# Loading one weight matrix in whole 8 KB rows instead of halves, with its matmuls grouped in two places of an unrolled loop

## The edit

A slot of the ring now holds one whole row of a modulation a partition (2048 columns, runs of 8 KB) instead of two half rows, so a modulation takes 16 slots, over two pairs. The copy, the transposes and the bias step are done after every second pair. The strips of a pair stand in two places, four slots at its start and four after the `states` matmuls, instead of five places. The loops over the pairs on all engines are written out instead of run as loops with registers. The number of strip matmuls and the bytes are the same. Not shown: two edits in the shared stage that only follow the new shape of `wa`.

```diff
@@ -353,9 +353,9 @@
 AR = 4
 
 
-def ada_rows(I, c, n):
-
-    return I["w_ada"].rearrange("l (k p) n -> p (l k) n", p=P)[:, 2 * n:2 * n + 2, bass.ds(c * 1024 + 2 * D, 1024)]
+def ada_rows(I, m, k):
+
+    return I["w_ada"].rearrange("l (k p) n -> p (l k) n", p=P)[:, k, m * D:(m + 1) * D]
...
@@ -400,7 +400,7 @@
-        wa = sb(st, "w_ada1", [P, AR, 2, 1024])
+        wa = sb(st, "w_ada1", [P, AR, D])
...
@@ -486,7 +486,7 @@
             pool.wait_ge(S("shift_used"), KC)
             pool.wait_ge(loaded[len(COLS) - 1], 16)
             for n in range(AR):
-                nc.gpsimd.dma_start(wa[:, n], ada_rows(I, 0, n)).then_inc(S(f"adah_loaded{n}"), 16)
+                nc.gpsimd.dma_start(wa[:, n], ada_rows(I, 2, n)).then_inc(S(f"adah_loaded{n}"), 16)
...
@@ -767,24 +766,14 @@
         def _(pool):
             ahead(pool, S, "z_proj", "hT_in", "sT_out", "s1_ready", "y_done", "xtok_in", "x_conv", "fin_out", "y_in", "adah_col")
 
-            def load(c, n):
-                nc.gpsimd.dma_start(wa[:, n % AR], ada_rows(I, c, n)).then_inc(ada_loaded[n % AR], 16)
-
-            for n in range(AR, SLOTS_A):
+            for n in range(AR, PAIRS * SLOTS_A):
                 pool.wait_ge(S("adah_used"), n - AR + 1)
-                load(0, n)
-            with pool.Fori(1, PAIRS) as c:
-                for n in range(SLOTS_A):
-                    pool.wait_ge(S("adah_used"), c * SLOTS_A + (n - AR + 1))
-                    load(c, n)
+                nc.gpsimd.dma_start(wa[:, n % AR], ada_rows(I, 2 + n // KC, n % KC)).then_inc(ada_loaded[n % AR], 16)
 
         def turns(eng, body):
 
-            with eng.Fori(0, HG) as c:
-                body(0, c, True)
-            with eng.Fori(HG, PAIRS - 1) as c:
-                body(1, c, True)
-            body(1, PAIRS - 1, False)
+            for c in range(PAIRS):
+                body(c // HG, c, c + 1 < PAIRS)
 
         @block.sync
         def _(sp):
@@ -840,41 +829,36 @@
 
                 def strips(n):
 
-                    pe.wait_ge(ada_loaded[n % AR], (c * 2 + (n // AR + 1)) * 16)
-                    if n == 0:
-                        pe.wait_ge(S("adah_col"), c + 1)
+                    i = c * SLOTS_A + n
+                    k = i % KC
+                    pe.wait_ge(ada_loaded[i % AR], (i // AR + 1) * 16)
+                    if k == 0:
+                        pe.wait_ge(S("adah_col"), i // KC + 1)
                     for j in range(4):
-                        mm = pe.matmul(ps[4][32 * j:32 * j + 32, :], cond[:, 2 * n + j // 2], wa[:, n % AR, j // 2, j % 2 * 512:(j % 2 + 1) * 512],
-                                       start=(n == 0), stop=(n == SLOTS_A - 1))
+                        mm = pe.matmul(ps[4][32 * j:32 * j + 32, :], cond[:, k], wa[:, i % AR, j * 512:(j + 1) * 512], start=(k == 0), stop=(k == KC - 1))
                     mm.then_inc(S("adah_used"), 1)
 
-                strips(0)
-                strips(1)
-                fed(0, FEED[0])
-                strips(2)
-                strips(3)
-                fed(FEED[0], FEED[2])
+                for n in range(AR):
+                    strips(n)
+                fed(0, FEED[2])
                 pe.wait_ge(S("xc_ready"), c + 1)
                 pe.wait_ge(S("sT_out"), c + 1)
                 for t in range(TILES):
                     mm = pe.transpose(ps[2][:, t * P:(t + 1) * P], xc[:, t * P:(t + 1) * P], C("ident"))
                 mm.then_inc(S("xtok_in"), 1)
-                strips(4)
                 fed(FEED[2], FEED[3])
                 pe.wait_ge(S("xq_ready"), c + 1)
                 pe.wait_ge(S("s1_ready"), c + 1)
                 for k, (d, t) in enumerate(((0, 0), (1, 0), (0, 1), (1, 2))):
                     mm = pe.matmul(ps[5][:, k * P:(k + 1) * P], xq[:, 2 + d, t], Btok[:, bass.ds(g, 1), t], start=True, stop=True)
                 mm.then_inc(S("states_in"), 1)
-                strips(5)
-                fed(FEED[3], FEED[4])
+                for n in range(AR, SLOTS_A):
+                    strips(n)
                 pe.wait_ge(S("s1_ready"), c + 2)
                 for k in range(4):
                     mm = pe.transpose(ps[2][:, k * P:(k + 1) * P], (h0, s1)[k // 2][:, k % 2], C("ident"))
                 mm.then_inc(S("hT_in"), 1)
-                strips(6)
-                strips(7)
-                fed(FEED[4], FEED[5])
+                fed(FEED[3], FEED[5])
                 pe.wait_ge(S("M_ready"), 4 * (c + 1))
                 pe.wait_ge(S("y_done"), c + 1)
                 for t in range(TILES):
@@ -888,10 +872,11 @@
                     at = d * LS + (t - 1) * P
                     mm = pe.matmul(ps[7][:, at:at + P], sT[:, k], Cm[:, bass.ds(g, 1), t * P:(t + 1) * P], start=True, stop=True)
                 mm.then_inc(S("yo_in"), 1)
-                pe.wait_ge(S("adah_row"), c + 1)
-                for i in range(4):
-                    mm = pe.transpose(ps[4][:, i * P:(i + 1) * P], arow[:, i * P:(i + 1) * P], C("ident"))
-                mm.then_inc(S("adah_T"), 1)
+                if c % 2:
+                    pe.wait_ge(S("adah_row"), c // 2 + 1)
+                    for i in range(4):
+                        mm = pe.transpose(ps[4][:, i * P:(i + 1) * P], arow[:, i * P:(i + 1) * P], C("ident"))
+                    mm.then_inc(S("adah_T"), 1)
                 fed(FEED[5], 2 * KC)
 
             FEED = (12, 14, 18, 22, 26, 28)
@@ -918,11 +903,12 @@
                 nc.scalar.copy(fin[:], ps[5][:, 0:2 * P].rearrange("p (d n) -> p d n", d=2)).then_inc(S("fin_ready"), 1)
                 act.wait_ge(S("hT_in"), c + 2)
                 nc.scalar.copy(sT[:], ps[2][:].rearrange("p (k n) -> p k n", k=4)).then_inc(S("sT_out"), 1)
-                act.wait_ge(S("adah_used"), c * SLOTS_A + SLOTS_A)
-                nc.scalar.copy(arow[:], ps[4][:]).then_inc(S("adah_row"), 1)
+                if c % 2:
+                    act.wait_ge(S("adah_used"), c * SLOTS_A + SLOTS_A)
+                    nc.scalar.copy(arow[:], ps[4][:]).then_inc(S("adah_row"), 1)
             turns(act, body)
 
-        STEPS = 4 + 5 + 1
+        STEPS = 4 + 5
 
         @block.vector
         def _(dve):
@@ -969,12 +955,9 @@
                     link(nc.vector.tensor_tensor(y[:, LC:T], y[:, LC:T], yo[:, d], ALU.add))
                 link(nc.vector.tensor_tensor(y[:], y[:], z[:, 0], ALU.mult))
                 nc.vector.tensor_tensor(mixed[:, bass.ds(c, 1)].rearrange("p a t -> p (a t)"), y[:], z[:, 1], ALU.mult).then_inc(S("y_done"), 1)
-                dve.wait_ge(S("adah_T"), c + 1)
-                turned = ps[4][:].rearrange("p (i j r) -> p j i r", i=4, j=4)[:, :, :, 0:2]
-                col = modT[:, bass.ds(c * 8 + 2 * KC, 8), :].rearrange("p (h i) a -> p h i a", h=2)
-                bias = par[:, bass.ds(c * 8 + 2 * KC, 8)].rearrange("p (h i) -> p h i", h=2).unsqueeze(3).to_broadcast([P, 2, 4, 2])
-                link(nc.vector.tensor_tensor(col, turned[:, 0:2], bias, ALU.add))
-                nc.vector.tensor_tensor(col, col, turned[:, 2:4], ALU.add).then_inc(S("adah_col"), 1)
+                if c % 2:
+                    dve.wait_ge(S("adah_T"), c // 2 + 1)
+                    ada_column(nc, ps[4], par, modT, 2 + c // 2).then_inc(S("adah_col"), 1)
                 assert link.n == STEPS
             turns(dve, body)
 
```

More of the change, by code:

```diff
@@ L459, in _ @@
                 src = I["w_ada"].rearrange("l (k p) n -> p (l k) n", p=P)[:, n, 0:D]
-                sp.dma_start(wa[:, n % AR].rearrange("p a b -> p (a b)"), src).then_inc(S(f"shift_loaded{n % AR}"), 16)
+                sp.dma_start(wa[:, n % AR], src).then_inc(S(f"shift_loaded{n % AR}"), 16)
                 if n == 8:
@@ L525, in strips @@
                 pe.wait_ge(S(f"shift_loaded{n % AR}"), (n // AR + 1) * 16)
-                block = wa[:, n % AR].rearrange("p a b -> p (a b)")
                 for j in range(4):
-                    mm = pe.matmul(ps[6][32 * j:32 * j + 32, :], cond[:, n], block[:, j * 512:(j + 1) * 512], start=(n == 0), stop=(n == KC - 1))
+                    mm = pe.matmul(ps[6][32 * j:32 * j + 32, :], cond[:, n], wa[:, n % AR, j * 512:(j + 1) * 512], start=(n == 0), stop=(n == KC - 1))
                 mm.then_inc(S("shift_used"), 1)
```

## The computation

```python
def trunk_layer(x, mod, p, states):
    shift_m, scale_m, gate_m, shift_f, scale_f, gate_f = [mod[:, i, None, :] for i in range(N_MOD)]
    h = rms_norm(x, p["norm_mix_g"]) * (1 + scale_m) + shift_m
    proj = h @ p["w_in"]
    y_ssd, h_f, h_b = ssd_mixer(proj[..., :N_SSD_IN], p, states[0], states[1])
    y_rwkv, s_f, s_b = rwkv7_mixer(proj[..., N_SSD_IN:], p, states[2], states[3])
    mixed = jnp.concatenate([y_ssd, y_rwkv], axis=-1).astype(x.dtype) @ p["w_out"]
    x = x + gate_m * mixed
    h = rms_norm(x, p["norm_ffn_g"]) * (1 + scale_f) + shift_f
    x = x + gate_f * expert_choice_ffn(h, p)
```

## The kernel as it stood

| | before |
|---|---|
| time, median of 3 runs | 2285.6 us (2284.28 to 2290.23) |
| profiled execution: time, span | 2284.89 us, 2283.2 us |
| TensorE matmul busy, of the span | 2114.5 us (93%) |
| VectorE, ScalarE, GpSimd busy | 836.1, 401.8, 157.8 us |
| DMA moved | 594.00 MB, mean 260 GB/s |
| stage of the SSD heads, by its first strips and the last VectorE instruction | 198.8 to 460.7 us |

### Its profile

The page is one execution under the profiler, slowest core; times in us unless marked ns, Lnnn a source line. Parts: engine busy times, 40 slices in busy tenths (PEclk is TensorE's granted clock), DMA queues, the critical chain, the costliest instruction groups (busy, mean ns, idle before and its releaser), DMA issues. The chain is left out here.

```text
span 2283.2 us, 38517 instructions
## 1 busy us (share of the span) xinstructions
PE 2114.5 (93%) x16493; PEld 1074.5 (47%) x16493; DVE 836.1 (37%) x1833; ACT 401.8 (18%) x809; POOL 157.8 (7%) x188
## 2 busy tenths in 40 slices
PE   5799999999999999999999889999998998999886
PEld 2355555456666666666666543334322432243222
DVE  2234443535566656656541122222222222222123
ACT  2122222212332233223101110001000100010002
POOL 0000111101011001101101100000000000000000
PEclk9899999999999999999999989999999999999998
DMA  9965999932111121211213499999999999999996
GB/s 386 352 193 182 344 346 347 328 80 60 52 50 44 42 54 41 53 43 40 67 53 109 160 383 420 422 422 422 422 422 423 421 422 423 422 422 422 423 422 266
DMA packets 238577, 594.00 MB, mean 260 GB/s; under 512 B 24893, under 2 KB 165463, under 8 KB 185559
## 3 DMA queue, kind: packets, MB, share of 16 engines
q1 hardware_dynamic: 221015, 524.61, 60.2%
q0 software_dynamic: 17408, 67.11, 7.6%
HBM read 586.86 MB, written 4.82 MB: 259 GB/s over the span
## 5 line engine op out<-in xcount | busy, mean ns | idle before, releaser
L1231 PE MATMUL bank<-arena,w_rkv 128*128 128x384 f32 x736 | 271.7, 502 | 4.4 <-ACT raw_rkv L1468 4.4
L2084 PE MATMUL bank<-arena,picked 128*64 128x512 f32 x928 | 254.7, 604 | 16.7 <-DMA arena<-exp_w_up 13.3
L2286 DVE TENSOR_TENSOR x_sum<-x_sum,bank 128x512 f32<-128x512 f32 x180 | 115.6, 684 | 313.8 <-PE bank L2064 313.8
L2084 PE MATMUL bank<-w_early,picked 128*64 128x512 f32 x640 | 183.3, 612 | 7.4 <-DMA w_early<-exp_w_up 6.4
L1231 PEld LDWEIGHTS bank<-arena,w_rkv 128*128 128x128 f32 x736 | 130.1, 189 | 89.7 <-issue 17.4
L832 PE MATMUL bank<-arena,w_xz 128*128 128x384 f32 x448 | 155.0, 494 | 0.0
L2084 PEld LDWEIGHTS bank<-arena,picked 128*64 128x64 f32 x928 | 76.4, 138 | 155.1 <-issue 154.8
L2173 ACT COPY gu<-bank 112x512 f32<-112x512 f32 x32 | 17.2, 588 | 640.2 <-PE bank L2084 640.2
L2084 PE MATMUL bank<-w_exp,picked 128*64 128x512 f32 x328 | 114.4, 603 | 8.3 <-DMA w_early<-exp_w_up 4.7
L1203 POOL TENSOR_TENSOR WI<-WX,cst 128x384 f32<-128x384 f32 x80 | 81.0, 1028 | 592.1 <-DVE WX L1673 385.2
L832 PEld LDWEIGHTS bank<-arena,w_xz 128*128 128x128 f32 x448 | 81.7, 190 | 77.6 <-issue 28.5
(11 more groups left out here) (439 smaller groups left out, 2900.5 us busy)
## 6 DMA issues: line engine op xcount, KB each, us to landing
w_ada<-w_ada POOLq DMA_DIRECT2D x64, 1024.0 KB, 8.7
arena<-exp_w_down SPq DMA_DIRECT2D x60, 1024.0 KB, 24.2
arena<-exp_w_up SPq DMA_DIRECT2D x58, 1024.0 KB, 25.6
arena<-exp_w_gate SPq DMA_DIRECT2D x58, 1024.0 KB, 26.3
w_early<-exp_w_up SPq DMA_DIRECT2D x41, 1024.0 KB, 24.6
w_early<-exp_w_down SPq DMA_DIRECT2D x40, 1024.0 KB, 24.9
w_early<-exp_w_gate SPq DMA_DIRECT2D x39, 1024.0 KB, 26.3
w_ada<-w_ada SPq DMA_DIRECT2D x32, 1024.0 KB, 11.2
```

What stands on the lines that cost most here:

```text
L1231: mm = pe.matmul(ps[feed_bank(i)][:, 0:T], spare[:, n] if first else w[:, m % 3, n % 8], hT[:, n % KC], start=(n % KC == 0), stop=(n % KC ...
L2084: mm = pe.matmul(ps[b][COLS[j], :], picked[:, k, at:at + 64], halves[j][:, c * 1024 + b * 512:c * 1024 + (b + 1) * 512], start=(k == 0), s ...
L2286: V.tensor_tensor(y, y if e else x, ps[(LAST_BANKS[i // 2 % 3] if e == LAST else 6) + i % 2][:], ALU.add).then_inc(S("added"), 1)
```

## Forecast, written ahead of the run

The prediction took TensorE to set the pace in the SSD heads, with full DMA engines that no middle pair waits for. Savings of 6.5 us less 1.5 us for bunching left 5 us: 2280.5 us, range 2273 to 2296.

## On the chip

The kernel now needs 1.4% more time.

The changed kernel takes 2318.82 us (median of 4 runs, 2314.41 to 2319.98) against 2284.94 us of the kernel before: a ratio of 1.0141, with a 95% interval of 1.0119 to 1.0163. The change makes the kernel slower by 1.4%, where the prediction had it 0.2% faster.

The account below looks back on a forecast made before the run.

Parts of the forecast that it names:

- That TensorE sets the pace and nothing in a middle pair waits for the DMA engines: SSD heads stage: TensorE sets the pace at 34.30 us a pair; DMA share is 1.02, yet no middle pair waits.
- The charge of 1.5 us for bunching: Strip slots in the SSD heads: four come free within 3.64 us, asking for 4 MB; few short waits, 1.5 us.
- The way to the other side: SSD heads: second bunches 2.5 us late, or z weights held up so, 8 times: 2299 us; over 0.3% slower, chance 0.21.
- The saving of 6.5 us on TensorE: SSD heads stage: transposes save 1.8 us, shorter waits for the modulation's column 1.9, strips standing together 2.8; sum 6.5 us.
- That longer runs gain nothing and cost nothing by themselves: Loads in the SSD heads: longer runs gain nothing by themselves where TensorE sets the pace; no cost was charged.

## Review

### Why the prediction was wrong

The kernel was forecast at 2280.5 us and measured at 2318.82, 1.41% slower than before (1.19 to 1.63%). The main cause is that the change puts four strip slots at the start of each pair, just behind the point where the z weights are asked for. The z weights are the second half of what the projection of the next pair needs, 1 MB a pair in runs of 512 B. Freed together, the four slots put 4 MB of loads on GpSimd's queue while z is still under way on SyncE's, and z lands too late. With that first place alone spread out again (two slots, twelve matmuls, two slots) the kernel took 2277.0 us, 0.21% less than the kernel before; with the second place alone spread out it took 2322.2 us. TensorE waited 30.2 us for z in six pairs in the changed kernel, and 0.6 us with the first place spread out.

**That TensorE sets the pace and nothing in a middle pair waits for the DMA engines: right for the kernel before, but it hid how little was spare.** A share of busy time near 1 beside no wait was read as two engines in balance. What counts is the slack of each transfer against its own use. In the kernel before the z weights landed 6.4 to 13.1 us after their issue over six pairs and were used some 13 us after it: 3 us spare in the third pair, next to nothing in two others (13.0 and 13.1 us), in one of which TensorE's weight loads already waited 0.2 us for z. In the third pair they landed 9.8 us after their issue; with 8 KB packets and two slots behind them (the strips in five places again), 11.5; with four slots, 18.0. The step from two slots to four is 2 MB more, and it cost 6.5 us there; by an estimate from the 0.39 MB that the strips' queue moved in a microsecond beside z, the two slots (2.1 MB) take 5.4 us.

**The charge of 1.5 us for bunching: this is the step that failed.** It was worked out from rates: 4 MB at 355 GB/s take 11.3 us and the rest of the pair is 13 to 16 us, so the strips' own slots arrive in time (with 1,048,576 bytes to a slot it is 4.19 MB and 11.8 us, which changes nothing here). They did: no strip matmul waited for its slot in the changed kernel. The charge weighed the bytes that all queues share, and not how late z lands among them. While both queues had work the DMA engines took as many packets from one as from the other: between 280 and 281 us both moved 54, mostly of 8 KB on the strips' queue and 512 B on z's. While the bunch lasted, z's queue got 0.03 MB in a microsecond and the strips' 0.39. The queue with short packets waited out the bunch of the other: in the third pair the last strip of the bunch landed at 290.5 us and z at 291.6. The Trainium skill, page "DMA: Bandwidth & Descriptors", section "Queues, rings and completion order", says that each engine goes round the queues that have work and drains a whole packet, typically some 9 to 17 descriptors, before it switches. The trace agrees that the queues take turns, and not by bytes; its packets are single runs, 54 on either side, and how many of them make up one turn isn't shown.

**The way to the other side was named but priced too low.** The prediction had the z weights held up by 2.5 us a pair as its strongest way to be slower, 2299 us. The hold-up was right; it was 5.0 us in each of six pairs (30.2 / 6), and with each wait TensorE's granted clock went down from 1.00 to 0.50, that is from 2.4 to 1.2 GHz: the 448 matmuls of the projection took 163.2 us instead of 155.0. Together these are 38 us of waiting and slower matmuls. The last pair's wait for VectorE grew by another 4.0 us, while 2.6 us of waiting for the column and 3.0 us for strip slots went; the span grew by 34.8, and what is left between was not taken apart.

**The saving of 6.5 us on TensorE: of the right size, but only once z is not held up.** In the profiled executions the stage of the SSD heads took 263.5 us before the change and 257.8 us (197.02 to 454.85) with the first place alone spread out: 5.7 us less. As a whole that kernel came out 0.21% (0.06 to 0.36%) faster than before, by the ratio 4.8 us of 2283.6. With all five places of before the kernel was 0.24% (0.13 to 0.35%) faster, about as much, but its stage took 262.6 us (199.01 to 461.58), only 0.9 us less; in that one profile the rest of the gain lies outside the stage that was changed, and why isn't shown. How the saving splits between grouping, longer runs, written-out pairs and the column at every second pair was not measured.

**That longer runs gain nothing and cost nothing by themselves: no cost was found.** With the strips in five places again and the 8 KB runs kept, the kernel was not slower than before (0.24% faster). With packets of 4 KB instead of 8 KB and all else as changed the kernel took 2313.3 us, 1.40% (1.13 to 1.67%) over the kernel before, the same loss as with 8 KB. My own theory after the result, that the long packets are to blame, fell with this run. Half as long a packet means twice as many of them in the bunch, and z still landed at 17.2 us.

**Holding the bunch back doesn't mend it.** With the four loads issued only after z had landed, the waits for z went from 30.2 us to none, which shows that sharing made z late; but the strips of the second place then came late by 16.9 us in all, and the kernel took 2303.3 us, 0.87% more than before.

### What to carry to other kernels

When a change moves where buffers come free, look up which other transfer is under way at that moment and how long after its issue it is used; its slack, and not the mean rate of the queues, says whether the new bunch costs anything. Here a load in short runs beside a burst of longer ones was served packet for packet, and landed about when the burst ended, with 8 KB as with 4 KB packets: it had 2048 packets, the burst 512 or 1024. Spread the frees, or at least keep the burst away from the transfer with the least slack: here moving two slots by twelve matmuls was worth 1.6% (1.0141 against 0.9979 of the kernel before).

### What the runs showed of the hardware that I had not expected

- Two DMA queues that both had work got the same number of packets, whatever their size: 54 to 54 in a microsecond with 8 KB against 512 B, 93 to 93 with 4 KB against 512 B.
- A queue that is being starved can also hold up its issuer. SyncE's issue of four small loads behind the z weights took 5.5 to 9.1 us in the six starved pairs of the changed kernel (7.21 in the third), and 1.75 or 1.76 us in the same pairs where the bunch was held until z had landed. It does not always do so: with 4 KB packets it took 6.5 to 8.6 us in four pairs and 1.76 in the other two, the third among them, though z came late there too. The x weights, issued next, lost little by it: in the third pair their buffer was free at 286.65 us and they were asked for at 287.19.
- Each wait of 4 to 6 us for z came with a granted clock of 0.50, which began before the wait was over. In the third pair it stayed there until about 296, though TensorE had gone back to work at 291.61. The wait is paid for twice.

The third pair's issue of the four small loads with the bunch held, and with 4 KB packets:

```profile
276.69 1.75 SPq L368 DMA_DIRECT2D seg<-rows_cum  x4
```

```profile
278.78 1.76 SPq L373 DMA_DIRECT2D seg<-rows_cum  x4
```
